# Folding two heads in two column tiles, and tiled filler matmuls, in a two-layer fp32 decoder trunk on eight cores

### Which function is being tuned?

```python
for i in range(DEPTH):                      # DEPTH = 2, D_MODEL = SEQ = 1024
    mk, mv = split(mem @ w_mem_kv[i])       # 256 tokens, 4 heads of 64
    if i % 2 == 0:
        q, k, v, qm = split(x @ a_w_in)     # 12 heads of 64
        mix = dilated_attention(q, k, v)
    else:
        u, v, qm = split(x @ b_w_in)
        mix = causal_chunk_sgu(gelu(u), gelu(v), ...)
    mo = memory_attention(qm, mk, mv)
    y = concatenate([mix, mo]) @ w_out[i]
    x = layer_norm(DN_ALPHA * x + y, ...)
    f = (silu(x @ w_gate[i]) * (x @ w_up[i])) @ w_down[i]   # D_FF = 2816
    x = layer_norm(DN_ALPHA * x + f, ...)
```

### What does the change do?

The fold of a pair becomes two matmuls with a 128x64 stationary tile each, one that writes rows 0 to 63 of the result and one that writes rows 64 to 127. The matmuls of `keep_awake` become smaller ones on parts of the array: at the start 64 rows by 128 columns, at ("T", "m1") 128 rows by 32 columns with 64 moving columns, at ("norm", 2) 64 rows by 32 columns. Their counts change from 2 to 5 at ("T", "m1") and from 5 to 2 at ("norm", 2). `own` is `(slice(0, 64), slice(64, 128))`, and `ps` is the whole of PSUM, eight banks of 512 columns.

```diff
     def keep_awake(n, b):
         for i in range(n):
-            nc.tensor.matmul(bank(b), heads_T[:, 0, :], heads_T[:, :, :], start=True, stop=True)
+            if b == 7 and n == 4:
+                for r in range(2):
+                    rows = slice(64 * r, 64 * r + 64)
+                    nc.tensor.matmul(bank(b - r, 256), heads_T[rows, 0, :], heads_T[rows, 0:2, :], start=True, stop=True)
+            elif b == 7:
+                for c in range(4):
+                    cols = slice(32 * c, 32 * c + 32)
+                    nc.tensor.matmul(ps[cols, 512 * b:512 * b + 64], heads_T[:, 0, cols], heads_T[:, 0, 0:64], start=True, stop=True)
+            else:
+                for c in range(4):
+                    cols = slice(32 * c, 32 * c + 32)
+                    for r in range(2):
+                        rows = slice(64 * r, 64 * r + 64)
+                        nc.tensor.matmul(ps[cols, 512 * (b + 4 * r):512 * (b + 4 * r) + 256], heads_T[rows, 0, cols],
+                                         heads_T[rows, 0:2, :], start=True, stop=True)
...
         for t in range(2 if is_mem(q) else 1):
             for hd in range(2):
-                mm = nc.tensor.matmul(mix_bank(q)[:, t, :], folds[:, HD * (1 - hd):HD * (1 - hd) + P], heads_T[:, 2 * t + hd, :],
-                                      start=hd == 0, stop=hd == 1)
+                mm = nc.tensor.matmul(mix_bank(q)[own[hd], t, :], folds[:, HD:2 * HD], heads_T[:, 2 * t + hd, :],
+                                      start=True, stop=True)
...
-    AWAKE = {("v", 0, 0): (4, 7), ("T", "m1"): (2, 7), ("norm", 2): (5, 0)}
+    AWAKE = {("v", 0, 0): (4, 7), ("T", "m1"): (5, 7), ("norm", 2): (2, 0)}
```

### What did one profiled run look like?

The page is one execution under the profiler, slowest core; times in us unless marked ns, Lnnn a source line. Parts: engine busy times, 40 slices in busy tenths (PEclk is TensorE's granted clock), DMA queues, the critical chain, the costliest instruction groups (busy, mean ns, idle before and its releaser), DMA issues.

```text
span 498.3 us, 7102 instructions; the slowest of 8 cores (493.8 to 498.3 us)
## 1 busy us (share of the span) xinstructions
PE 470.3 (94%) x2702; PEld 408.0 (82%) x2702; DVE 381.8 (77%) x510; ACT 310.1 (62%) x423; POOL 20.4 (4%) x16
## 2 busy tenths in 40 slices
PE   7999999999999999798999999998987999999993
PEld 4999889998899998677788888897866688888883
DVE  5696556563466346789998998999997889998984
ACT  4766265454243334766877877668873688877871
POOL 0000000000000000200000300010013000030000
PEclk9999999999999999988999999999997999999998
DMA  8998431151122252899999999999999999999101
GB/s 252 318 324 299 130 105 57 50 165 48 43 83 88 86 173 81 245 329 333 341 303 326 337 333 320 338 326 331 326 330 330 329 333 312 325 337 327 58 0 42
DMA packets 32021, 114.76 MB, mean 230 GB/s; under 512 B 3690, under 2 KB 4074, under 8 KB 31988
## 3 DMA queue, kind: packets, MB, share of 16 engines
q1 hardware_dynamic: 29672, 107.77, 66.2%
q10 hardware_dynamic: 2316, 6.55, 4.2%
HBM read 113.78 MB, written 0.52 MB: 229 GB/s over the span
## 4 chain that ended last, share of the span: by engine, by line
PE 82%; DVE 11%; ACT 2%; DMA 2%; issue 2%; SPq 0%; DVEq 0%; ACTq 0%
PE ps L492 25%; PE ps L493 24%; PE ps L494 24%; DVE low L474 5%; PE ps L762 2%; DMA raw<-xT 2%; PE ps L813 2%; PE ps L1058 1%; PE ps L702 1%; PE ps L701 1%; DVE memT L474 1%; PE ps L852 1%; DVE PT L782 1%; DVE st L968 1%; DVE r L965 1%
## 5 line engine op out<-in xcount | busy, mean ns | idle before, releaser
L474 DVE TENSOR_TENSOR low<-raw,high 128x1024 fp32r<-128x1024 f32 x190 | 228.5, 1252 | 14.0 <-ACT high L469 13.6
L469 ACT ACTIVATE high<-raw 128x1024 fp32r<-128x1024 f32 x190 | 194.5, 1058 | 35.8 <-PE ps L494 31.8
L492 PE MATMUL ps<-high,rTh 128*128 128x512 f32 (+1 forms) x208 | 81.7, 393 | 3.0 <-DVE rTl L986 2.2
L494 PE MATMUL ps<-high,rTl 128*128 128x512 f32 (+1 forms) x208 | 80.3, 386 | 0.0
L493 PE MATMUL ps<-low,rTh 128*128 128x512 f32 (+1 forms) x208 | 80.3, 386 | 0.0
L492 PE MATMUL ps<-high,xTh 128*128 128x256 f32 (+1 forms) x208 | 61.3, 295 | 2.9 <-DVE low L474 1.9
L493 PE MATMUL ps<-low,xTh 128*128 128x256 f32 (+1 forms) x208 | 60.5, 291 | 0.0
L494 PE MATMUL ps<-high,xTl 128*128 128x256 f32 (+1 forms) x208 | 60.5, 291 | 0.0
L492 PEld LDWEIGHTS ps<-high,rTh 128*128 128x128 f32 x208 | 39.1, 188 | 11.4 <-DVE rTl L986 2.9
L494 PEld LDWEIGHTS ps<-high,rTl 128*128 128x128 f32 x208 | 39.1, 188 | 8.1
L493 PEld LDWEIGHTS ps<-low,rTh 128*128 128x128 f32 x208 | 39.2, 188 | 7.2
(11 more groups left out here) (129 smaller groups left out, 725.9 us busy)
## 6 DMA issues: line engine op xcount, KB each, us to landing
raw<-w SPq DMA_DIRECT2D x190, 512.0 KB, 16.5
B<-bias ACTq DMA_DIRECT2D x12, 512.0 KB, 3.4
raw<-xT SPq DMA_DIRECT2D x8, 512.0 KB, 11.3
raw<-memT SPq DMA_DIRECT2D x4, 512.0 KB, 9.7
wsT<-wsT SPq DMA_DIRECT2D x1, 768.0 KB, 12.2
X<-x SPq DMA_DIRECT2D x1, 512.0 KB, 3.9
out<-X SPq DMA_DIRECT2D x2, 256.0 KB, 2.0
folds<-folds ACTq DMA_DIRECT2D x1, 96.0 KB, 9.6
```

What stands on the lines that cost most here:

```text
L469: nc.scalar.activation(high, raws[RAW_SLOT[u]][:, :], ACT.Copy).then_inc(sem("unit_high"), 1)
L474: nc.vector.tensor_tensor(low, raws[RAW_SLOT[u]][:, :], high.bitcast(F32), ALU.subtract).then_inc(sem("unit_low"), 1)
L492: nc.tensor.matmul(dst, xh, wh, start=first, stop=False)
L494: return nc.tensor.matmul(dst, xl, wh, start=False, stop=last)
```

### How long did it take before?

| what | value |
| --- | --- |
| time, median of 3 runs | 499.83 us (498.63 to 502.76) |
| profiled execution, span of its slowest core | 498.3 us |
| spans of the 8 cores in it | 493.8 to 498.3 us |
| TensorE busy | 470.3 us, 94%, 2702 matmul records |
| weight loads | 408.0 us, 82% |
| VectorE busy | 381.8 us, 77% |
| ScalarE busy | 310.1 us, 62% |
| chain that ended last, TensorE's share | 82% |
| read from memory | 113.78 MB, 229 GB/s over the span |

### What happened to the run time?

Slower: a run takes 0.64% more time than it did.

| what | before | after |
| --- | --- | --- |
| time, median of 20 runs each | 501.49 us | 504.52 us |
| ratio of the runs compared, 95% interval | | 1.0064 (1.0045 to 1.0082) |
| profiled execution, slowest core | 498.3 us | 500.6 us |
| spans of the 8 cores in it | 493.8 to 498.3 us | 496.9 to 500.6 us |
| TensorE busy | 470.3 us | 468.7 us |

What follows compares the result with a forecast made beforehand. TensorE was taken to bound the kernel over most of its length (busy 94% of the span, 82% of the chain of waits). Sum: 499.8 - 0.5 - 0.2 + 0.3, about 499.3 us; range 496.8 to 502.3.

Steps and rivals of the forecast that it cites:

- Shorter filling frees at most 0.4 us there: Second norm: weight load of the transposes starts at 394.42, when X arrives, matmuls hold the array until 394.80; at most 0.4 us freed.
- 0.1 to 0.2 us at each switch of tile shape: Before and after each of the eight folds: a switch of tile shape takes perhaps 0.1 to 0.2 us, by estimate.
- a net gain of 0.5 us: The folds: two heads side by side save about half of 5.3 us; switches and the second memory team's fold reduce that.
- The 2.6 us: The folds: most that can go if the two heads in separate column tiles run side by side, half of about 5.3 us.
- a gap of 3.3 us near 379 us: Near 379 us: VectorE's splits set this gap, granted clock 0.50 after it; the change leaves it.
- That tiles overlap: Before the transposes of the second memory team: 4 passes become 40 small ones, staying near 1.2 us if tiles overlap fourfold.
- the strongest counter-case: Tiled passes do not overlap: 4.8 us ahead of the transposes, 3 us late, 1 us colder start, drains at folds; 504 us.
- a loss of 0 to 1 us: At the start: filling may last 3.4 us and idle time 4 us, so the first group runs at the lower clock.

### Why was the prediction wrong?

The forecast was 499.3 us, no change that matters (its terms, 499.8 - 0.5 - 0.2 + 0.3, add up to 499.4); measured were 504.52 us, and 0.64% (0.45 to 0.82%) over the kernel before. Part of the distance is the base: the three runs before it had a median of 499.83 us, twenty runs have 501.49. The change itself costs about 3 us where 0.4 us were to be gained.

**The main cause: the short filler in the second norm lets the clock fall.** The filler is a run of matmuls whose result nobody reads, ahead of the transposes of X in the step ("norm", 2). The step of the prediction that failed is "Shorter filling frees at most 0.4 us there": it looked only at when the array comes free for the transposes, and put the clock behind the norm at nothing. Its term in the sum was a gain of 0.2 us. What it counted did come: with the full filler the transposes began 0.43 us after the first half of X was ready (on seven of eight cores), with the short one 0.06 us after it. But the next matmul with weights came only 0.04 us sooner on six cores (2.40 instead of 2.44 us after X's first half) and 0.14 us later on the other two.

What it left out cost more. The filler shrank from 4.46 to 1.09 us, TensorE stood idle for 2.74 us before the transposes (and did only 4 short ones in the 1.1 us after), and the granted clock fell on all eight cores: 0.57 to 0.83 from 394 to 402 us, where all had 1.00. Such a mean is made of stretches at 1.00 and at 0.50, which is 1.2 GHz, and the first products behind the norm start 0.43 us apart instead of 0.23 on the slowest core. The stage from the transposes of X to the next transposes of hidden rows took 20.37 us instead of 18.53, and nothing behind it catches up: from there to the last matmul both kernels need 76.75 us. Since the stage also begins earlier, the net loss is smaller than these 1.84 us: from the start of the filler to the transposes of X it was 3.83 us instead of 4.29, which leaves 1.4 us.

With the full filler put back in that norm alone, the stage took 18.49 us and the mean span of the eight cores lay 1.25 us above the kernel before. With the short one kept there and the full filler put back at the start instead, on the same chip, it was 2.5 us. So this filler is worth 1.2 us, with an error of 0.3. With nine tiled repetitions (4.12 us), a filler as long as the full one, the stage was 18.60 us and the mean span +1.3. So the length of the filling counts here, not its shape. Of the 2.4 us by which the mean span grew (497.1 to 499.5), this filler is about half, the folds are some 0.6 us, and 0.6 us stay open.

**The folds.** A fold puts the high and low parts of two heads into one tile; there are eight, six for a pair of heads and two for a team of four. The forecast took half of 5.3 us off at most, gave back 0.1 to 0.2 us at each switch of tile shape, and counted a net gain of 0.5 us. Sixteen switches at that price are already 1.6 to 3.2 us against 2.6 at most. The halves came: 0.78 to 0.38 us between the first and last start for the team of four, 0.33 to 0.17 for a pair. The first switch costs 0.09 us and the one back 0.17 us. The price of a switch was right; the gain and the sum were not: a pair has only 0.17 us to win and pays 0.26, and six of the eight folds are pairs. The 2.6 us were the sum of the recorded durations, which overlap; by starts the eight folds spanned 0.78, 0.85 and six times 0.33 to 0.61 us, of which half is under 2 us. With the fold alone the mean span was 0.6 us longer, with an error of 0.2 (ratio 0.9997, 0.9972 to 1.0022, on the slowest core), a loss rather than the forecast gain, though in the time of the slowest core it is not clear of noise. The Trainium skill, TensorEngine Tiling (Array Packing), Key Properties, says that changing the tiling mode drains TensorE, and the trace agrees in that both switches cost time, 0.09 and 0.17 us.

There is also a pattern. In the seven profiled kernels with the new fold, 54 of 56 cores show a granted clock of 0.50 for a while between 370 and 392 us, behind the fold of m1 (the four memory heads of layer 1); before, 4 of 8 did, in the one execution that was profiled. The fillers are not needed for it: with the fold alone and all fillers full it is 8 of 8. In the changed kernel the stretch from that fold to the transposes behind it took 6.25 us instead of 5.18, and the next one, up to the filler of the norm, 11.40 instead of 12.26, so most of it was made up. That the shorter fold is the reason was not tested. The forecast had a gap of 3.3 us near 379 us with the low clock behind it, both left as they were. After the change one core of eight still has a gap of that length, and on the other seven the low clock begins ahead of the gap.

**The fillers as such.** That tiles overlap was right, and more so than assumed: the 40 small passes before the transposes of m1 took 0.77 us, not 1.2, and the strongest counter-case (passes one after another, 4.8 us) did not happen. The Trainium skill, TensorE: Matmul & The Clock Gate, Part 3, says that tiles of the array run concurrently with starts some 4 ns apart; the trace has the two row tiles at the start within 0.01 us of each other. The slower outcome came by the other road, fillers that became too short.

**The start.** The filler ahead of the first group of matmuls also became short. Forecast were a filling of 3.4 us, 4 us idle and a loss of 0 to 1 us. The trace has 3.79 us, 3.4 to 5.4 us idle, and all eight cores beginning at 0.21 us per 256-column product instead of 0.12. That part of the picture was right, but no price of it is to be seen. The stage up to the transposes of the queries took 53.98 us instead of 53.04, yet with only the fold changed and the full filler in place it took 53.72. From the first filler matmul to those transposes the five kernels with a long filler at the start took 61.4 to 62.5 us, the three with the short one 62.1 to 62.6. In the timed runs, with the full filler put back there alone, the mean span stayed at +2.5 us, and put back beside the norm's it changed +1.25 to +1.3. The full filler protects the first group on some cores only: with it put back, five of eight cores still began slowly, and the wait for the first weights varies by microseconds from core to core (1.6 to 4.0 us of it in the kernel before).

**Before the transposes of m1.** The gap there is 0.79 us, and the transposes start when the probabilities are ready, as forecast. From the last matmul ahead of this filler to the first one behind the transposes it is 2.81 us instead of 2.82, so the filler costs nothing there. Still, the kernel with full fillers at the start and in the norm, and this one short, stands at +1.3 us, and the one with the fold alone at +0.6. A kernel with all three fillers tiled and long, this one too, had +2.5, of which its overlong filler in the norm took 1.2, so it stands at +1.3 as well. These 0.7 us (with an error of 0.3) are open; this filler was not tried by itself.

### What carries over to other kernels?

A filler is measured in microseconds, up to the moment at which the awaited data arrive: packing it into tiles makes each repetition cheaper in time, so the count has to go up (here 9 instead of 2), and too many are as bad as too few (12 held the transposes back by 1.2 us). Column tiles for a few short matmuls between full ones pay only if what they save exceeds the two switches, here 0.26 us. When one place of a prediction is weighed for the clock, weigh every place where TensorE's idle time grows.

### What did the runs show of the hardware that was not expected?

- Passes on eight tiles of 64 rows by 32 columns kept the granted clock at 1.00 on all eight cores through 4.12 us of filling and behind it.
- The switch back to the full array costs more than the one away from it: 0.17 against 0.09 us, at four of the five folds between busy neighbours at full clock; at the fifth, with transposes behind it, both are 0.09 us.
- The record of the granted clock can miss the first slow stretch. On one core of the changed kernel the window below says 1.00, while its products of 256 columns start 0.21 us apart (9.06, 9.28, 9.49), the pace of 1.2 GHz. At the start, the distance of the starts is the better witness.

```profile
8.68 0.58 PE L492 MATMUL ps<-high,xTh 128*128 128x256 f32 x1 [3.42 <-DVE low L474]
9.06 0.41 PE L493 MATMUL ps<-low,xTh 128*128 128x256 f32 x1
9.28 0.41 PE L494 MATMUL ps<-high,xTl 128*128 128x256 f32 x1
9.49 0.41 PE L492 MATMUL ps<-high,xTh 128*128 128x256 f32 x1
```

```profile
8.60:13.20 4.60, 4.52 (x21) 4.52 (x22) 1.70 (x3) 1.45 (x2) 0.00 (x0) 1.00 0.93 305
```
